# A hybrid decoder layer on one core: filler matmuls in seven places of attention and delta stages, and a norm root moved ahead of a gate sigmoid

**Profile.** How to read it: one execution, slowest core, us unless ns; L and a number is a source line. 1 busy time by engine, 2 the same in 40 slices (tenths; PEclk the granted TensorE clock), 3 DMA queues, 4 the chain that set the end, 5 groups by cost and what they waited for, 6 DMA issues and landing times.

```text
span 1437.3 us, 18819 instructions
## 1 busy us (share of the span) xinstructions
PE 1366.3 (95%) x6776; PEld 759.6 (53%) x6776; DVE 438.5 (31%) x1172; ACT 257.6 (18%) x532; POOL 24.4 (2%) x54
## 2 busy tenths in 40 slices
PE   8999998999999999999999999999999999999998
PEld 6887777897577443443435434344343443434433
DVE  4036342545742312132122321332213322132222
ACT  4222723212303110111101111011110111101111
POOL 3000000000000000000000000000000000000000
PEclk9999988999999999999999999999999999999999
DMA  8754321213399679999999999999999999999995
GB/s 266 244 167 126 93 63 59 88 59 114 130 347 365 274 271 417 418 418 418 417 416 418 418 418 417 416 419 419 418 418 417 418 418 418 418 416 418 419 418 233
DMA packets 119365, 464.42 MB, mean 323 GB/s; under 512 B 7555, under 2 KB 43501, under 8 KB 86512
## 3 DMA queue, kind: packets, MB, share of 16 engines
q1 hardware_dynamic: 117632, 458.29, 80.5%
q0 software_dynamic: 1520, 5.40, 1.3%
q10 hardware_dynamic: 176, 0.22, 0.1%
HBM read 459.09 MB, written 5.83 MB: 323 GB/s over the span
## 4 chain that ended last, share of the span: by engine, by line
PE 75%; DMA 13%; DVE 4%; SPq 3%; ACT 3%; issue 2%; DVEq 0%; ACTq 0%
PE bank L663 71%; DMA ring<-in_w_mlp 12%; PE bank L667 4%; SPq L506 3%; DVE arena L2138 0%; ACT arena L1619 0%; DMA arena<-in_x_prompt 0%; ACT arena L1346 0%; DVE arena L2147 0%; DVE arena L2144 0%; ACT arena L1483 0%; ACT ring L1368 0%; ACT arena L1482 0%; DVE arena L2140 0%; ACT L1346 0%
## 5 line engine op out<-in xcount | busy, mean ns | idle before, releaser
L663 PE MATMUL bank<-ring,arena 128*64 128x512 f32 (+3 forms) x3272 | 707.8, 580 | 39.6 <-ACT arena L1619 20.8
L663 PEld LDWEIGHTS bank<-ring,arena 128*64 128x64 f32 (+2 forms) x3272 | 240.2, 138 | 470.4 <-issue 419.0
L663 PE MATMUL bank<-arena 128*128 128x128 f32 (+10 forms) x1768 | 333.5, 339 | 12.6 <-ACT arena L1346 3.5
L663 PEld LDWEIGHTS bank<-arena 128*128 128x128 f32 (+4 forms) x1768 | 237.8, 185 | 119.5 <-issue 49.0
L663 PE MATMUL bank<-arena,ring 128*128 128x264 f32 (+1 forms) x1136 | 269.7, 394 | 2.5 <-ACT ring L1368 1.2
L663 PEld LDWEIGHTS bank<-arena,ring 128*128 128x128 f32 x1136 | 215.9, 195 | 49.3 <-issue 12.0
L2126 DVE COPY arena<-bank 128x512 f32<-128x512 f32 x32 | 22.1, 691 | 516.7 <-PE bank L663 516.7
L667 PE MATMUL bank<-arena 128*128 128x128 f32 (+6 forms) x592 | 88.7, 285 | 11.8 <-DMA arena<-in_x_prompt 5.9
L1623 ACT ACTIVATE arena<-bank 128x512 f32<-128x512 f32 x32 | 19.1, 597 | 398.4 <-PE bank L663 398.4
L667 PEld LDWEIGHTS bank<-arena 128*128 128x128 f32 (+6 forms) x592 | 68.3, 145 | 32.8 <-issue 18.4
L1619 ACT ACTIVATE arena<-bank 64x512 f32<-64x512 f32 x63 | 37.2, 591 | 198.0 <-PE bank L663 197.3
(11 more groups left out here) (326 smaller groups left out, 413.7 us busy)
## 6 DMA issues: line engine op xcount, KB each, us to landing
ring<-in_w_mlp SPq DMA_DIRECT2D x381, 1024.0 KB, 19.7
ring<-in_w_in SPq DMA_DIRECT2D x25, 1024.0 KB, 5.2
ring<-in_w_branch SPq DMA_DIRECT2D x6, 1024.0 KB, 8.3
ring<-in_w_mem_kv SPq DMA_DIRECT2D x4, 1024.0 KB, 16.0
ring<-in_cache_mem_k SPq DMA_DIRECT2D x4, 1024.0 KB, 5.1
ring<-in_cache_mem_v SPq DMA_DIRECT2D x4, 1024.0 KB, 6.8
ring<-in_w_out SPq DMA_DIRECT2D x4, 1024.0 KB, 9.1
arena<-in_w_mlp SPq DMA_DIRECT2D x3, 1024.0 KB, 11.3
```

The source lines that it names most:

```text
L663: return nc.tensor.matmul(out, lhsT, rhs, start=start, stop=stop, skip_group_check=True)
```

**Timings so far.**

- time, median of 3 runs: 1440.87 us (1437.22 to 1442.82)
- profiled execution, its own time: 1439.73 us
- its span in the profile: 1437.3 us
- TensorE busy (matmul): 1366.3 us, 95%
- VectorE, ScalarE, GpSimd busy: 438.5, 257.6, 24.4 us
- HBM traffic, mean over the span: 323 GB/s
- HBM traffic, 540 to 1400 us: 417 to 418 GB/s, DMA engines fully busy
- mean TensorE clock granted over the span: 0.988
- `late` and branch matmuls, 128x264, x1136: mean 394 ns of one
- chain of waits, shares: TensorE 75%, DMA 13%, VectorE 4%, SyncE's queue 3%, ScalarE 3%

**Computes.**

```python
h = rms_norm(x, ln1_gain)
q_s, k_s, v_s, q_g, k_g, v_g, z_g, a_g, b_g, q_m, gate_logits = jnp.split(h @ w_in, IN_OFFSETS, axis=-1)
o_swa = sliding_window_attention(rms_norm(q_s), k_all, v_all, pos0, swa_sinks)   # 8 heads of 64, window 128
o_g, new_s = gated_delta_rule(l2_norm(qg), l2_norm(kg), vg, g, beta, gdn_state)  # 4 heads of 128, after conv + SiLU
o_g = rms_norm(o_g, gdn_norm) * jax.nn.silu(z_g)
o_m = memory_attention(rms_norm(q_m), mem_k, mem_v)                              # 4 heads of 128, 256 memory tokens
gates = jax.nn.sigmoid(gate_logits)                                              # 3 x 1024
mixed = jnp.einsum('blnc,ncd->blnd', stack([o_swa, o_g, o_m]), w_branch)
x = x + jnp.sum(gates * mixed, axis=2) @ w_out
h2 = rms_norm(x, ln2_gain)
x = x + moe_ffn(h2, ...)       # softmax over the top 4 of 32 experts, two matrices an expert, clamped SwiGLU
```

**Modification.** A helper `stay_awake(bank, n, width)` moves to the head of TensorE's list and gets a width. It issues n float32 matmuls of the constant `ones` (128x128) with the transposed input `xT`, into a bank whose content is then not needed. It is now called with width T (264 columns) in seven places: 1, 2, 1, 3, 2, 3 and 3 matmuls, 15 in all. The three calls with width 512 in the router are as before in what they issue. On ScalarE, `norm_root(3)` now stands ahead of `gate_sigmoids(1)` and not behind it.

```diff
+        def stay_awake(bank, n, width=512):
+            for _ in range(n):
+                mm(bank[:, 0:width], ones, xT_flat[:, 0:width])
...
         attend("mm", 8, (7, 8, 9), mm_scores, mm_values, mm_turn)
+        stay_awake(B[3], 1, T)
         pe.wait_ge(*at("late_out", 10))
         pe.wait_ge(*at("mm_o", 4))
...
         tr(B[7][0:NB, P:2 * P], vsT[:, 2 * P:T]).then_inc(sem("swa_nat"), 1)
+        stay_awake(B[3], 2, T)
         pe.wait_ge(*at("k_dup", 1))
         pe.wait_ge(*at("swa_rows_ready", 2))
...
         attend("sw", 8, (10, 11, 12, 13, 14), sw_scores, sw_values, sw_turn)
+        stay_awake(B[3], 1, T)
         pe.wait_ge(*at("sw_o", 4))
...
                 ins.then_inc(sem("ss_kT_ps"), 1)
+        stay_awake(B[3], 3, T)
         pe.wait_ge(*at("ss_q", 1))
...
                 pe.wait_ge(*at("gd_cum_evac", 1))
+                stay_awake(B[0], 2, T)
...
         pe.wait_ge(*at("gd_dec", 2))
         for c in range(2):
+            if c:
+                stay_awake(B[2], 3, T)
             for h in range(H_G):
                 ins = tr(B[1 + c][:, P * h:P * h + P], cv[:, 4 + h, P * c:P * c + P])
...
+        stay_awake(B[0], 3, T)
         pe.wait_ge(*at("gdn_state_ready", 1))
         pe.wait_ge(*at("gs_kq", 1))
...
         late_to_sbuf(26, 27)
+        norm_root(3, 1.0 / HD_G)
         gate_sigmoids(1)
-        norm_root(3, 1.0 / HD_G)
         gate_sigmoids(2)
```

More of the change, by code:

```diff
@@ L1091, in _ @@
         branch(2)
-        def stay_awake(bank, n):
-            for _ in range(n):
-                mm(bank[:, :], ones, xT_flat[:, 0:512])
         def router_round(i):
```

**Effect.** New time over old: 0.9892, so faster.

The kernel after took 1424.24 us (median of 4 runs, 1423.68 to 1428.04) beside 1441.73 us before, a ratio of 0.9892 with a 95% interval of 0.9874 to 0.991: 1.1% or about 16 us faster (17.5 us between the two medians). These four executions are on the lucky side: with five more, run later, the median of nine is 1426.9 us, about 14 us faster than the kernel before. Its profiled execution took 1423.68 us with a span of 1421.2 us, and its mean granted clock was 0.999 where it had been 0.988.

What follows compares the result with a forecast made beforehand. The prediction took TensorE, partly at half clock, to bound the stretch from 190 to 370 us. Its sum: 1440.9 - 6.5 (fillers) - 2 (norm root) - 1.7 (spell behind it) + 0.5 (filler cost) = 1431 us, range 1423 to 1439.

Steps and rivals of the forecast that it cites:

- The stages where the change acts lie on TensorE's path, and their gain reaches the end in full.: Between 190 and 370 us waits lie almost wholly on TensorE; the expert-weight stream from 540 us starts on slots freed earlier.
- Each low spell begins right after short idle gaps, which fillers close.: Four 36 us stretches hold 33 us at half clock, begun by gaps such as 1.28 us; at most 16 us returns.
- Fillers bring back 6.5 of at most 13 us up to 273 us.: First three stretches: 26 us of low time, worth up to 13; 6.5 counted, for VectorE pacing and narrow work without filler.
- Moved norm root, 2 us.: At the wait for the norm root: the move takes the 1.96 us sigmoid off the 3.02 us wait, 2 us for sure.
- The remaining wait is so short that the spell behind it may go too, 1.7 us.: Behind the norm root's shortened wait: the half-clock stretch, worth up to 3.4 us, may vanish; 1.7 us counted.
- Fillers cost 0.5 us, 5.9 at most.: Fifteen fillers of at most 394 ns, 5.9 us if all on the path; waits absorb most, so 0.5 us counted.
- The strongest way to no gain: the clock falls all the same, 1442 us.: Clock falls slightly later; fillers at half clock before critical steps cost 3 to 4 us, eating the sigmoid's 2: 1442 us.

**Why the prediction was right, and where its sizes were off.**

The prediction was 1431 us, 10 us faster, with a range of 1423 to 1439; the time was 1424.24 us. The main cause of the measured gain is TensorE's clock: the time at half clock fell from 34 us to 3.4 us between the two profiled executions, and that gave 12.6 of the 16.1 us by which their spans differ. What a kept clock is worth shows plainest in a run with the norm root in its old place and six more fillers in the wait for it, so that the gap was filled and not shortened: the work behind the gap began no earlier (4.97 us after the norm sums ahead of it, 4.96 before), and the products from the first to the third query product behind it took 6.06 us instead of 8.97, 2.9 us less by the clock alone.

That it is the fillers that raise the clock rests on many executions. Call one minus the mean clock, times the span, the missing clock. It was 18.4 us on average in 22 executions of the kernel before, 15.6 us in ten with the norm root moved alone, 8.6 us in ten with the fillers alone, and 4.1 us in nine with both.

The clock also explains the spread of each kernel. In 22 executions of the kernel before, the time went from 1436.2 to 1442.9 us; less the missing clock it was 1420.7 to 1422.7. In ten of the kernel with fillers and the root in its old place, 1427.2 to 1442.3 us became 1424.2 to 1426.6. From one execution of a kernel to the next, a microsecond of missing clock costs about a microsecond.

Between kernels it is not so simple. Less the missing clock, the mean is 1421.7 us for the kernel before and 1419.8 with the root moved alone, 1425.0 with the fillers alone and 1423.1 with both: the move takes 1.9 us either way, as the shorter wait does, and the fillers add 3.2 us either way. In the two profiled executions the like is seen: 15.3 us of missing clock went and 12.6 us were gained, and no filler made the work behind it later. By the starts compared there, the rest of the low time lay on waits and cost nothing. Whether the fillers cost something in other executions is not shown; at the same mean clock of 0.990 the kernel with the fillers alone took 1439.32 us and the kernel before 1436.22.

- *The stages where the change acts lie on TensorE's path, and their gain reaches the end in full.* Right. The kernel after was 16.03 us ahead at the third branch's products and 16.1 us at the end, though the expert weights fill the DMA engines from 540 us on: their stream began earlier too (416 GB/s at 520 to 540 us, where it had been 303).
- *Each low spell begins right after short idle gaps, which fillers close.* Right on average, wrong as a rule. The fall at 252.5 us in the kernel before came behind a gap of only 0.32 us. Even with fillers one came at 236.5 to 239.5 us in all five traces that have every one of them, behind gaps of 0.15 and 0.39 us around 22 products of one column. What sets off a spell stays open.
- *Fillers bring back 6.5 of at most 13 us up to 273 us.* This is the term that was mis-sized: the clock gained 9.7 us there in the profiled execution. I had halved the bound for work paced by VectorE and for places without filler. But the samples' narrow value products, at 252 us in the kernel before, got no filler of their own and still ran at full clock (the step over them gained 1.7 us; in the other trace of the kernel after the clock fell among them, from 246 to 250 us), and the step over the window scores, between which TensorE waits 0.18 to 0.6 us for VectorE, gained 2.2 us.
- *Moved norm root, 2 us.* Right: 1.85 us, the wait fell from 3.02 to 1.17 us. With the root moved alone the kernel took 1435.86 us, 5 us less, of which its trace gives 1.85 to the wait and 1.3 to the low spell behind it, cut from 6.8 to 3.4 us; 1.2 of the rest lay in places that the move does not touch.
- *The remaining wait is so short that the spell behind it may go too, 1.7 us.* It gave 2.9 us in the profiled pair, and that was luck. Four traces have this 1.17 us wait, and only this one has no spell behind it: it lasted 3.4 us with the root moved alone, 6.8 us with four of the fillers taken out, and 13.7 us in the second trace of the unchanged kernel after. The two traces in which fillers left a gap of only 0.28 or 0.35 us there have none.
- *Fillers cost 0.5 us, 5.9 at most.* In the profiled execution no cost is seen: behind three fillers the samples' narrow score products still waited 0.15 us for VectorE, and at all seven places the work behind the fillers came as soon as before, to within 0.01 us. Over all executions up to 3 us are not excluded, as said above. The bound itself was wrong: 394 ns is the mean of one record, and a float32 matmul leaves two. Fifteen fillers are 30 records (6776 became 6806), at about 0.5 us a pair some 7 us.
- *The strongest way to no gain: the clock falls all the same, 1442 us.* It is real, but for single executions and not for the median. With the fillers and the root in its old place one execution of ten took 1442.3 us; the kernel after, in nine, went up to 1434.85 us.

Some of the distance between 1431 and 1424 us is luck and not the change's. 1.2 us of the gain was there at 20 us, before anything that the diff touches, and was not there in the second trace of the same kernel. And the four executions came out well: the median of all nine of the kernel after is 1426.9 us, about 14 us faster than before.

What stays open: what sets off a low spell, and whether any small shift of the work would do some of what the fillers do, which no run tests; whether the root's new place or more fillers make low spells rarer, or whether the kernel with fillers alone had bad luck (four of ten executions at a mean clock of 0.993 or less, against one of nine). And which of the seven calls are needed: only two were taken away, in one execution (1432.86 us).

**What to carry to other kernels.**

Where TensorE bounds a stage, read its granted clock in short windows before counting anything else: here 31 us less at half clock gave back 12.6 us that no row of busy time shows, 9.7 of them in the stages where fillers stand in gaps in which TensorE waits anyway, at no cost seen in the trace. Keep fillers shorter than the gap, and count a float32 matmul as two records. Judge such a change by many executions and by time against mean clock, since one execution may have kept or lost the clock by chance; a low spell that is gone in one trace proves little; and shorten the wait itself where an independent operation stands in it, since that gain (1.85 us) came in every trace with the root moved and no filler in its wait.

**What the runs showed of the hardware that was not expected.**

The length of an idle gap did not tell whether the clock would fall. In the kernel before it stayed at 1.00 through a gap of 1.96 us, and fell at 252.5 us behind gaps of only 0.39 and, 1.3 us ahead of the fall, 0.32 us. The timeline of TensorE in the kernel before at these gaps (in brackets, behind the row), and the window in which the long one lies:

```profile
243.88 0.42 PE L667 MATMUL bank<-arena 128*64 128x128 f32 x1 [0.39 <-DVE arena L1849]
...
251.21 7.30 PE L663 MATMUL bank<-arena,ring 128*128 128x8 f32 x32 [0.32 <-DVE arena L1862]
...
338.81 1.96 PE L663 MATMUL bank<-ring,arena 128*32 128x128 f32 x64 [1.96 <-DVE arena L1959]
```

```profile
324.00:360.00 36.00, 32.79 (x238) 25.99 (x237) 18.51 (x43) 8.43 (x12) 0.79 (x1) 1.00 0.34 121
```

The same program fell or did not fall at the same place: behind the 1.17 us wait the clock stayed at 1.00 in one trace of the kernel after, and was at 0.50 for 13.7 us in the other. The first microseconds differ as well: the 40 transposes at about 6 us took 10.21 us in one trace of the kernel after and 9.48 in the other, where 20 such transposes at 158 us took 2.37; the clock column shows 1.00 for all of them, so what slows the start is not shown. A spell can also last while TensorE is shown busy throughout (12.00 of 12.00 us at 0.50). In steady stretches of every trace the clock was at one of two levels, 1.00 or 0.50. The Trainium skill, "TensorE: Matmul & The Clock Gate", Part 1, states the same two levels, 2.4 and 1.2 GHz; the traces agree. The same part says that the monitor's timer runs free of the kernel, so that the moment of a change varies between executions; no trace here shows the timer, but mean clocks from 0.988 to 0.998 in ten executions of one kernel agree with it.
